# Expert weights in 4 KB runs per partition, a two-bank down projection, and a tail with its sums first and four stores

**Trace summary.** How to read it: one execution, slowest core, us unless ns; L and a number is a source line. 1 busy time by engine, 2 the same in 40 slices (tenths; PEclk the granted TensorE clock), 3 DMA queues, 4 the chain that set the end, 5 groups by cost and what they waited for, 6 DMA issues and landing times.

```text
span 1276.3 us, 16872 instructions
## 1 busy us (share of the span) xinstructions
PE 1244.6 (98%) x5718; PEld 1019.3 (80%) x5718; DVE 966.4 (76%) x1045; ACT 745.7 (58%) x822; POOL 5.6 (0%) x10
## 2 busy tenths in 40 slices
PE   7999999999999999999999999999999999999994
PEld 6788888777877888888888888888888888888882
DVE  5657666677777855556557999899979999899985
ACT  5644454543442444444446777777767777767773
POOL 0000000000000000000000000000000000000000
PEclk9999999999999999999999999999999999999997
DMA  9586556644544566677548999899999999899952
GB/s 333 172 305 182 182 182 184 202 140 145 187 131 149 173 205 197 196 247 252 169 132 307 366 387 386 298 326 388 375 330 330 347 379 381 291 327 385 378 212 68
DMA packets 170571, 329.54 MB, mean 258 GB/s; under 512 B 11548, under 2 KB 12285, under 8 KB 169986
## 3 DMA queue, kind: packets, MB, share of 16 engines
q1 hardware_dynamic: 165280, 319.86, 73.2%
q10 hardware_dynamic: 5218, 8.74, 2.0%
HBM read 326.46 MB, written 2.10 MB: 257 GB/s over the span
## 4 chain that ended last, share of the span: by engine, by line
PE 51%; issue 47%; DVE 1%; ACT 0%; DMA 0%; POOLq 0%; DVEq 0%; POOL 0%; ACTq 0%
PE bank L1287 15%; PE bank L1288 14%; PE bank L1294 14%; PE bank L1413 2%; PE bank L1431 1%; PE bank L1405 1%; PE bank L1370 0%; PE bank L1502 0%; DMA x_tok<-in_x 0%; PE bank L1392 0%; PE bank L1317 0%; PE bank L1468 0%; PE bank L1349 0%; DVE z_all L798 0%; PE bank L1573 0%
## 5 line engine op out<-in xcount | busy, mean ns | idle before, releaser
L700 DVE TENSOR_TENSOR w_lo<-raw,w_hi 128x1024 fp32r<-128x1024 f32 x400 | 484.3, 1223 | 200.2 <-ACT w_hi L366 176.7
L366 ACT ACTIVATE w_hi<-raw 128x1024 fp32r<-128x1024 f32 x212 | 223.4, 1058 | 256.6 <-PE bank L1294 256.3
L1287 PE MATMUL bank<-w_hi,feat_hi 128*128 128x512 f32 x632 | 254.6, 403 | 2.5 <-ACT w_hi L366 2.5
L1287 PE MATMUL bank<-w_hi,mid_hi 128*128 128x512 f32 x632 | 248.2, 393 | 0.0
L1288 PE MATMUL bank<-w_hi,feat_lo 128*128 128x512 f32 x632 | 247.1, 391 | 0.0
L700 DVE TENSOR_TENSOR w_lo<-raw_more,w_hi 128x1024 fp32r<-128x1024 f32 x192 | 232.5, 1223 | 18.7 <-ACT w_hi L379 4.2
L1288 PE MATMUL bank<-w_hi,mid_lo 128*128 128x512 f32 x632 | 246.2, 390 | 0.0
L379 ACT ACTIVATE w_hi<-raw_more 128x1024 fp32r<-128x1024 f32 x192 | 202.0, 1060 | 58.5 <-PE bank L1294 58.5
L379 ACT ACTIVATE w_hi<-raw 128x1024 fp32r<-128x1024 f32 x188 | 199.2, 1061 | 55.3 <-PE bank L1294 55.3
L1294 PE MATMUL bank<-w_lo,mid_hi 128*128 128x512 f32 x632 | 190.4, 390 | 0.5 <-DVE w_lo L700 0.4
L1294 PE MATMUL bank<-w_lo,feat_hi 128*128 128x512 f32 x632 | 169.2, 389 | 0.0
(11 more groups left out here) (215 smaller groups left out, 892.1 us busy)
## 6 DMA issues: line engine op xcount, KB each, us to landing
raw<-in_w_in SPq DMA_DIRECT2D x144, 512.0 KB, 4.4
raw<-in_w_gate SPq DMA_DIRECT2D x96, 512.0 KB, 5.6
raw_more<-in_w_up SPq DMA_DIRECT2D x96, 512.0 KB, 5.2
raw<-in_w_down SPq DMA_DIRECT2D x64, 512.0 KB, 6.0
raw_more<-in_w_down SPq DMA_DIRECT2D x64, 512.0 KB, 6.0
raw<-in_w_out SPq DMA_DIRECT2D x32, 512.0 KB, 4.6
raw_more<-in_w_gate SPq DMA_DIRECT2D x32, 512.0 KB, 6.2
raw<-in_w_up SPq DMA_DIRECT2D x32, 512.0 KB, 5.8
```

What stands on the lines that cost most here:

```text
L366: nc.scalar.activation(w_hi[:, u % SPLIT], raw[:, u % RAW], ACT.Copy).then_inc(hi_done, 1)
L700: V.tensor_tensor(w_lo[:, u % SPLIT], slot(u), w_hi[:, u % SPLIT], ALU.subtract).then_inc(lo_done, 1)
L1287: mm(acc[b], hi[:, k, cols], w_hi[:, s, j], start=first and j == 0, stop=False)
```

**Old kernel.**

- Time, median of 3 runs: 1276.21 us (1275.31 to 1276.38)
- The profiled execution's own time: 1278.13 us
- Its span: 1276.3 us
- TensorE matmul busy: 1244.6 us (98%)
- VectorE busy: 966.4 us (76%)
- ScalarE busy: 745.7 us (58%)
- DMA, mean over the span: 258 GB/s
- Mean granted TensorE clock: 0.992

**Computes.**

```python
x = x + hier_moe(rms_norm(x, g_ffn), ...)      # 4 groups of 4 experts, D_MODEL 2048, D_EXPERT 512, 256 tokens
return rms_norm(x, g_final)

# hier_moe: top-1 group, then top-2 experts in it
act = silu(einsum('bsd,edf->bsef', h, w_gate)) * einsum('bsd,edf->bsef', h, w_up)
return einsum('bsef,efd->bsd', act * comb[..., None], w_down)

# rms_norm(x, g): x * rsqrt(mean(x*x) + EPS) * g
```

**Change tried.**

1. Gate and up weights: partition p of a unit takes rows 2p and 2p+1 of the 256 (one run of 4 KB) in place of rows p and 128+p (two runs of 2 KB). The gather takes every second column of the tokens as its stationary operand, to match.
2. Down weights: a unit is 128 rows x 1024 columns (4 KB runs) in place of 256 rows x 512 columns. One unit feeds two accumulator banks, and `down` waits for `w_lo` of the unit before its first matmul.
3. Banks 4 and 5 are complete after unit 91 and banks 6 and 7 after unit 95 (before: after 89, 91, 93 and 95). Their evictions stand behind the splits of units 96, 97, 99 and 99 of the group (before: 93, 95, 97 and 98).
4. Tail: the first two products x*g (for the ScalarE quarter 0) are formed between the evictions, into the free `bias` tile; the reduction of the sums of squares and the mean stand ahead of the two other products; the output leaves in four stores of 128 x 1024 in place of eight of 128 x 512.

```diff
                         for u in range(8):
                             src = w[bass.ds(e, 1), u * UK * P:(u + 1) * UK * P, :].rearrange(
-                                "e (j p) n -> p (e j) n", p=P)
+                                "e (p j) n -> p (e j) n", j=UK)
...
-                        for c in range(4):
-                            for u in range(2):
-                                src = w_down[0][bass.ds(e, 1), u * UK * P:(u + 1) * UK * P,
-                                                c * N:(c + 1) * N].rearrange("e (j p) n -> p (e j) n", p=P)
+                        for c in range(2):
+                            for k in range(4):
+                                src = w_down[0][bass.ds(e, 1), k * P:(k + 1) * P,
+                                                c * UK * N:(c + 1) * UK * N].rearrange(
+                                    "e p (j n) -> p (e j) n", j=UK)
                                 load_m(i8, pos, src)
...
-            for b, h in ((0, 2), (0, 0), (1, 2), (0, 1), (0, 3), (1, 0), (1, 3), (1, 1)):
-                cols = slice(h * N, (h + 1) * N)
-                if h < 2:
-                    sp.wait_ge(S["y_out_act"], 2 * b + h + 1)
-                else:
-                    sp.wait_ge(S["y_out_dve"], b + 2 * (h - 2) + 1)
-                sp.dma_start(out[0, b * P:(b + 1) * P, cols], wide_t[:, b, cols]).then_inc(S["out_done"], 16)
+            for b in range(TB):
+                for c, done in ((0, "y_out_act"), (1, "y_out_dve")):
+                    cols = slice(c * W, (c + 1) * W)
+                    sp.wait_ge(S[done], 2 * b + 2)
+                    sp.dma_start(out[0, b * P:(b + 1) * P, cols], wide_t[:, b, cols]).then_inc(S["out_done"], 16)
...
-                    act.wait_ge(unit_done, 8 * i8 + (90 + 2 * q))
+                    act.wait_ge(unit_done, 8 * i8 + 92 + 4 * (q // 2))
                     y_evac(q)
...
-                    hooks.setdefault((93, 95, 97, 98)[q], []).append(lambda q=q: y_evac_here(q))
+                    hooks.setdefault((96, 97, 99, 99)[q], []).append(lambda q=q: y_evac_here(q))
...
-                    act.wait_ge(S["x_scaled"], 2 * q + b + 1)
-                    nc.scalar.activation(wide_t[:, b, cols], wide_t[:, b, cols], ACT.Copy,
+                    act.wait_ge(S["x_scaled" if q else "x_first"], b + 1)
+                    nc.scalar.activation(wide_t[:, b, cols], bias[:, b] if q == 0 else wide_t[:, b, cols], ACT.Copy,
                                          scale=rstd[:, 3, b:b + 1]).then_inc(S["y_out_act"], 1)
...
+            def scaled_first(n):
+
+                dve.wait_ge(S["gl_in"], 16)
+                dve.wait_ge(S["sc_add"], 8 * n + 2)
+                for s in range(2):
+                    scaled(s)
...
-                    for q in range(4):
+                    for q, after in enumerate(((0, 1), (), (2, 3), (4, 5, 6, 7))):
                         y_evac(i, q)
-                        for s in (2 * q, 2 * q + 1):
+                        for s in after:
                             scatter_add(i, s, s % 4)
+                        if q == 0:
+                            scaled_first(i)
...
-            dve.wait_ge(S["gl_in"], 16)
-            for s in range(3):
-                scaled(s)
             dve.wait_ge(S["sumsq3"], 4 * TB)
             link(V.tensor_reduce(stat[:, 20:22], stat[:, 56:64].rearrange("p (b q) -> p b q", b=TB), AX, ALU.add))
             mean_square(3, stat[:, 20:22])
+            scaled(2)
             scaled(3)
             dve.wait_ge(S["rstd_ready"], 5)
-            for h in range(2, D // N):
-                for b in range(TB):
+            for b in range(TB):
+                for h in range(2, D // N):
...
                 for kk in range(4):
-                    k = 4 * q + kk
+                    u, j = 2 * q + kk // UK, kk % UK
                     for b in range(TB):
-                        last = mm(bank[:, dst, kk * CAP:(kk + 1) * CAP], wide_t[:, b, k * P:(k + 1) * P], perm[:, b],
+                        last = mm(bank[:, dst, kk * CAP:(kk + 1) * CAP],
+                                  wide_t[:, b, u * UK * P + j:(u + 1) * UK * P:UK], perm[:, b],
                                   start=b == 0, stop=b == TB - 1)
...
-                    for c in range(4):
-                        gemm(i8, DOWN_AT[e] + 2 * c, 2,
-                             (act_hi[:, e % 2].rearrange("p (k s) -> p k s", k=4),
-                              act_lo[:, e % 2].rearrange("p (k s) -> p k s", k=4)),
-                             [bank[:, 4 + c]], hooks, rows=1, start=e == 0, stop=e == PER - 1)
+                    for c in range(2):
+                        for k in range(4):
+                            u = DOWN_AT[e] + 4 * c + k
+                            pe.wait_ge(lo_done, 8 * i8 + u + 1)
+                            hi, lo = (a[:, e % 2, k * P:(k + 1) * P] for a in (act_hi, act_lo))
+                            first, final = e == 0 and k == 0, e == PER - 1 and k == 3
+                            for j in range(UK):
+                                dst = bank[:, 4 + UK * c + j]
+                                mm(dst, hi, w_hi[:, u % SPLIT, j], start=first, stop=False)
+                                mm(dst, hi, w_lo[:, u % SPLIT, j], start=False, stop=False)
+                                last = mm(dst, lo, w_hi[:, u % SPLIT, j], start=False, stop=final)
+                            last.then_inc(unit_done, 1)
```

More of the change, by code:

```diff
@@ L178, in build @@
             "x_again", "x_mid", "x_hi",
-            "x_lo", "x_t", "x_scaled", "y_out_act", "y_out_dve", "y_ready", "yg_hi", "yg_lo", "yhy_hi_s", "yhy_lo_s", "ysg", "ysg_hi", "ysg_lo",
+            "x_lo", "x_t", "x_first", "x_scaled", "y_out_act", "y_out_dve", "y_ready", "yg_hi", "yg_lo", "yhy_hi_s", "yhy_lo_s", "ysg", "ysg_hi", "ysg_lo",
             "ysg_t", "z_t", "zpad_ready", "zt_ready")}
@@ L335, in _ @@
                     group(M8 + 12 * GROUPS + 12 * g, g)
-            for b, h in ((0, 2), (0, 0), (1, 2), (0, 1), (0, 3), (1, 0), (1, 3), (1, 1)):
-                cols = slice(h * N, (h + 1) * N)
-                if h < 2:
-                    sp.wait_ge(S["y_out_act"], 2 * b + h + 1)
-                else:
-                    sp.wait_ge(S["y_out_dve"], b + 2 * (h - 2) + 1)
-                sp.dma_start(out[0, b * P:(b + 1) * P, cols], wide_t[:, b, cols]).then_inc(S["out_done"], 16)
-            sp.wait_ge(S["out_done"], 16 * D // N * TB)
+            for b in range(TB):
[3 more added lines that the diff above has]
+                    sp.dma_start(out[0, b * P:(b + 1) * P, cols], wide_t[:, b, cols]).then_inc(S["out_done"], 16)
+            sp.wait_ge(S["out_done"], 32 * TB)
         @block.gpsimd
@@ L679, in _ @@
                     group(i8, i, first=True, last=True)
+                act.wait_ge(S["x_first"], 2 * (GROUPS + 1))
             act.wait_ge(S["rstd_ready"], 5)
@@ L1188, in scaled @@
                 cols = slice(q * N, (q + 1) * N)
-                V.tensor_tensor(wide_t[:, b, cols], x2_tok[:, b, cols], gl_row[:, cols],
-                                ALU.mult).then_inc(S["x_scaled"], 1)
+                dst = bias[:, b] if q == 0 else wide_t[:, b, cols]
+                V.tensor_tensor(dst, x2_tok[:, b, cols], gl_row[:, cols], ALU.mult).then_inc(
+                    S["x_scaled" if q else "x_first"], 1)
+            def scaled_first(n):
[3 more added lines that the diff above has]
+                    scaled(s)
             def group(i8, i, first, last):
@@ L1236, in group @@
                     hooks.setdefault(GATHER_AT[q] + 4, []).append(lambda q=q: gather_evac(i + 1, q, GATHER_BANK[q]))
-                    hooks.setdefault((93, 95, 97, 98)[q], []).append(lambda q=q: y_evac(i, q))
+                    hooks.setdefault((96, 97, 99, 99)[q], []).append(lambda q=q: y_evac(i, q))
                 splits(i8, SPLIT, 96 + SPLIT, hooks, slot_m)
@@ L1255, in _ @@
                 dve.wait_ge(S["sumsq3"], 4 * TB * (GROUPS + 1))
+                dve.wait_ge(S["x_first"], 2 * (GROUPS + 1))
             dve.wait_ge(S["sc_add"], 8 * GROUPS)
-            dve.wait_ge(S["gl_in"], 16)
-            for s in range(3):
-                scaled(s)
             dve.wait_ge(S["sumsq3"], 4 * TB)
@@ L1597, in gather_block @@
                 for kk in range(4):
-                    k = 4 * q + kk
-                    last = mm(bank[:, GATHER_FIRST[q], kk * CAP:(kk + 1) * CAP], wide_t[:, b, k * P:(k + 1) * P],
-                              perm[:, b], start=b == 0 and kk == 0, stop=b == TB - 1 and kk == 3)
+                    u, j = 2 * q + kk // UK, kk % UK
+                    last = mm(bank[:, GATHER_FIRST[q], kk * CAP:(kk + 1) * CAP],
+                              wide_t[:, b, u * UK * P + j:(u + 1) * UK * P:UK], perm[:, b], start=b == 0 and kk == 0, stop=b == TB - 1 and kk == 3)
                 if b:
@@ L1674, in down @@
                     pe.wait_ge(S["act_lo_s"], PER * i + e + 1)
-                    for c in range(4):
```

(8 more changed lines are left out.)

**Forecast.** TensorE was taken to bound the expert stage, so only the tail could move: 1276.2 - 0.8 (earlier final scale) + 0.6 (store wait) - 0.4 (larger runs, fewer issues), about 1275.6 us, range 1273.7 to 1277.6 us.

**Outcome.** The kernel needs nearly the same time, 0.22% more.

The changed kernel takes 1279.49 us (median of 9 runs, 1277.95 to 1279.86) against 1276.16 us for the kernel before: a ratio of 1.0022, with a 95% interval of 1.0013 to 1.0032. It is slower by 3.3 us. The profiled execution took 1279.86 us, with a span of 1278.1 us.

A forecast was written before the change was run, and what follows sets the result against it.

The forecast's parts named there:

- The tail: After the last group: final scale 0.8 us earlier, then 0.6 us lost at the first store and 0.4 us gained.
- What bounds the expert stage: Expert stage: TensorE is the bound, its matmuls busy without a gap over 340 us; nothing waits for DMA time.
- That the number of matmuls stays the same, so that 4 KB runs can only free DMA time: Expert stage: same matmul count after the change, so larger runs free only DMA time that nothing waits for.
- At most a few tenths for the later evictions: Expert stage: later evictions eat into a margin of about one unit; at most a few tenths of a microsecond new waiting.
- The wait for both halves of the weights ahead of the down projection: Earlier wait for `w_lo`: at most a few tenths of a microsecond, at the start of the last down projection.
- The strongest way to the slower side: VectorE falls behind, about 0.4 us lost in each of 16 down projections, about 1282 us; slower by over 0.2%: chance 0.09.
- the two banks that complete together: Last group: the last two banks complete together, so the adds end about 1 us later.
- a store's wait for two quarters: Output stores: a store must wait for two quarters, which costs 0.6 us.
- larger stores: End of the tail: larger runs and fewer issues take 0.4 us off; the 2 MB still need their transfer time.

**Why the prediction was wrong.**

The forecast was no change: 1275.6 us, in a range of 1273.7 to 1277.6 us. The kernel took 1279.49 us, 3.3 us more than before. The direction was missed. TensorE came to the end of the expert stage 4.13 us later in the trace: 2.2 us of it because the gather now reads every second column, 1.7 us because the evictions were moved later, 0.3 us at the start of the last down projection. The tail gave back only a part of that.

**What bounds the expert stage: right, and read too shallowly.** TensorE was the bound and DMA wasn't. The larger runs cut the DMA packets from 170,571 to 120,844 and the DMA share in the stage from 0.98-1.00 to about 0.95, and nothing became faster by it.

**That the number of matmuls stays the same, so that 4 KB runs can only free DMA time: the step that failed, and the main cause.** The matmul count is the same, but not the time of each. The weights' new row order makes the gather read its stationary operand at every second column, and on a stage where TensorE has no slack each nanosecond of that counts. A gather matmul's median went from 275 to 281 ns and its weight load's from 192 to 196 ns; a block of 16 went from 1.70 to 1.79 us, and the matmuls behind it were a little farther apart too. With adjacent columns in the changed kernel (wrong rows then meet the tokens, but the amount of work is the same), and all else left, TensorE reached the first scatter of the last group 2.16 us earlier, and the time fell from 1279.49 to 1276.23 us; 1.1 us of that fall lies behind this point, where the granted clock of the two traces differed. At every fourth column a block took 3.53 us and the kernel 1305.17 us. The Trainium skill, page "SBUF — State Buffer", section "Door 1: The DMA port swizzle", says that SBUF has 16-byte lines and that two or more accesses to one line are needed for full bandwidth. The traces agree in the main: four-byte elements at a step of two still hit such a line twice and pay 2% on the weight load (192 to 196 ns), at a step of four they hit it once and pay 71% (192 to 329 ns). They also show that two hits were not quite free. The same note of the Trainium skill counts a stride of 4 fp32 as free; here the step of four was the dear one, and the measurement decides.

**At most a few tenths for the later evictions: the second step that failed, by its size.** With two banks per down unit the accumulators complete later, and their four evictions were moved to the splits of units 96 to 99, right ahead of the next group's scatter adds. VectorE, 91% busy, then came to the first scatter add 3.31 us after the start of its scatter in place of 2.50 us, and TensorE's third scatter waited for it: 0.31 us of idle time that the trace names, about 0.56 us longer per boundary in all, 1.70 us at three. The kernel before with only the evictions moved lost 1.99 us at its three boundaries and took 1279.21 us; 1 us of its loss in the median lies outside the boundaries and was not isolated. I had looked at the margin of the splits and not at the adds that stand behind them.

**The wait for both halves of the weights ahead of the down projection: right.** The forecast gave a few tenths at the start of the last one; it was 0.3 us (0.31 us with only the two-bank down projection put into the kernel before). The strongest way to the slower side, 0.4 us in each of the 16 projections, did not occur: within a group the distance to the kernel before stayed constant to 0.02 us in the middle projections. The kernel got slower, by another way than the one named.

**The tail: right up to the first store as far as the runs show, and the stores were mis-sized.** The forecast had the final scale 0.8 us earlier (1.9 us off the path, less about 1 us for the two banks that complete together), then 0.6 us more for a store's wait for two quarters and 0.4 us less for larger stores. In the traces the way from the first scatter of the last group to the final scale took 16.62 us in place of 18.33 us, 1.7 us less, at differing clocks. From the scale to the first store it took 1.36 in place of 0.78 us, 0.6 us more as forecast. From there to the end it took 6.95 in place of 8.22 us: 1.3 us less, where the forecast had 0.4. With only the new tail put into the kernel before, and the clock down at the same place in both traces, 1.9 us left the way to the final scale, as forecast; the span was 2.7 us shorter, the median 0.7 us. The 1 us for the late banks can't be checked: there is no trace of the kernel before with full clock through the scatters. Two others have it, one with the old tail and one with the new, both with the new down projection: from the first scatter to the end they took 26.06 us (only the down projection changed) and 24.14 us (the whole change with adjacent columns). So the new tail saved 1.9 us there.

**What was left out: the clock in the tail.** TensorE waits there for up to 1.9 us at a time, and its granted clock may or may not fall. The kernel before has it at half speed at its first scatters in the profiled execution, which took 1278.13 us, while its median is 1276.2 us: in its timed runs a mean clock of 0.989 to 0.991 went with 1279.3 to 1281.2 us, one of 0.992 with 1278.0 to 1278.4 us and one of 0.993 to 0.995 with 1275.3 to 1276.7 us. So the two profiles differ by 1.7 us where the medians differ by 3.3 us, and the span alone understates the loss. With unused matmuls put into TensorE's waits, the changed kernel's last scatters ran at full clock and the reduction came 0.95 us earlier in the trace; the median fell by 0.6 us and the mean by 0.2 us, which is not clear of the spread. The Trainium skill, page "TensorE: Matmul & The Clock Gate", section "Part 1: The HAM clock gate", describes a gate with two levels that depends on how busy TensorE has been and varies from run to run. The traces agree, with 0.23 and 0.43 us between starts of the same matmuls, and with a wait of 1.87 us that was followed by half clock in the kernel before and one of 1.71 us that was not in the changed one.

**The sum.** In the traces the first scatter of the last group stood 4.13 us later, as told above. From there the way to the final scale gave back 1.71 us, the first store's wait took 0.58 us, and the stores gave back 1.27 us. That leaves 1.73 us, the difference of the two profiled executions (1279.86 and 1278.13 us). The medians lie 1.97 us under that of the kernel before and 0.37 us under that of the changed one, so they are 3.3 us apart. That the 1.97 us are all due to the half clock in that profile is likely by the mean clocks above, but no run isolates it.

**What to carry to other kernels.**

A new layout of one operand has to be followed to everyone who must match it: here 4 KB runs for DMA, which nothing waited for, were paid with a column step on the engine that was the bound. When a bound engine is 100% busy, compare the starts of the same instructions in both traces and not its busy share, since slower instructions keep it just as busy. And where an engine is 91% busy, a piece of work that is moved later delays whatever stands next in its queue; ask who waits for that.

**What the runs showed of the hardware.**

- A float32 weight load of 128 x 128 took 192 ns from adjacent columns, 196 ns at a step of two and 329 ns at a step of four; a block of 16 matmuls took 1.70, 1.79 and 3.53 us.
- The last 2.1 MB left in 7.0 us after the first issue with four stores of 512 KB, and in 8.2 us with eight of 256 KB.
- The same program's runs differ by over 2 us (1273.0 to 1276.75 us with only the new tail put into the kernel before) along with their mean granted clock, 0.996 to 0.991.
- Matmuls of 512 columns started 0.43 us apart at the granted clock of one half and 0.23 us apart at the full one.
